# Routing into experts: unread products during the ranks, VectorE's branch and weight steps among the slot choices, the weight gather behind the first gate products

## The diff under test

- TensorE: of the three-pass products of expert 0's first token tile, the third goes ahead of the transposes of the second tile (it stood behind them). Ahead of the ranks six products of 128 x 512 are added whose result nobody reads. The gather of the combine weights (`first_rows(1)`) stands behind pair 0's gate and up products, not ahead of them, and pair 0's `spread_T` behind its chunks and the next group's row places.
- VectorE: it branches right after the counts. `choose0` and the steps that make the combine weights go into the branches; in `sparse` they are issued between the slot choice, the halves of the low rows and the first chunks, and `Steps` is split so that a step can be posted and waited for later.
- ScalarE and VectorE: pair 0's chunk copies stand ahead of the wait for the spread transpose.

```diff
@@ -223,8 +223,14 @@
         self.eng, self.sem, self.n = eng, sem, 0
 
     def __call__(self, instruction):
+        self.post(instruction)
+        self.settle()
+
+    def post(self, instruction):
         self.n += 1
         instruction.then_inc(self.sem, 1)
+
+    def settle(self):
         self.eng.wait_ge(self.sem, self.n)
 
 
@@ -1038,10 +1044,12 @@
                         group_high(3)
                     act.wait_ge(S["unit_done"], RAW_FROM + (2 if p == 0 else 6 * p + 2))
                     A(sg[:, 0:w], PS[:, 0, 0:w], ACT.Silu).then_inc(S["g_silu"], 1)
+                    if p == 0:
+                        chunk(1, 0, DOWN_BANKS[0])
                     act.wait_ge(S["st_mm"], p + 1)
                     A(unread_sum[:, :], PS[:, 1, T:T + P], ACT.Copy, accum_out=slot_w[:, p:p + 1]
                       ).then_inc(S["pair_act"], 1)
-                    if p < 14:
+                    if 0 < p < 14:
                         chunk((p + 2) // 2, 2 * (p % 2), DOWN_BANKS[0])
                     if g < 3 and j == 1:
                         rows_high(g + 1)
@@ -1099,8 +1107,10 @@
 
             act.wait_ge(S["small_read"], 7 + 1)
             crowd = act.value_load(most[0:1, 0:1], min_val=0, max_val=2 * T)
+            done = step.n
             with act.If(crowd <= CROWD):
                 sparse()
+            step.n = done
             with act.Else():
                 every()
 
@@ -1807,6 +1817,10 @@
                 return tile_N(gate_up_at(0, half), t, hT, 4 * half, 4, [[PS[:, b, :] for b in DENSE]], half == 0,
                               half == 1, middle)
 
+            def unread(b, n):
+                for _ in range(n):
+                    mm(PS[:, b, :], hTh[:, 0, 0:P], hTh[:, 0:2, :].rearrange("p k t -> p (k t)"), start=True, stop=True)
+
             def ranks():
 
                 pe.wait_ge(S["rt_done"], 1)
@@ -1833,9 +1847,9 @@
                     product(PS[:, DENSE[0], :], [f(4 + k)[:, 0:P] for f in hT], [s[:, k, :] for s in w], False, k == 3)
 
             logits_and_dense()
-            first_tile((0, 1))
+            first_tile((0, 1, 2))
             to_T_tile(6, 1, hn, 24, 0)
-            first_tile((2, 3))
+            first_tile((3,))
             logits(1).then_inc(S["small_mm"], 1)
             dense(0, 1).then_inc(S["unit_done"], 1)
 
@@ -1886,6 +1900,7 @@
             w = split_unit(gate_up_at(0, 1), 4)
             for k in range(4):
                 if k == 1:
+                    unread(7, 6)
                     ranks()
                 if k == 3:
                     pe.wait_ge(S["hn_lo"], 2)
@@ -2006,7 +2021,6 @@
                     chunk(0, m, FIRST_CHUNK_BANKS[m % 3])
                     if m == 1:
                         rows_T(0)
-                first_rows(1)
                 pe.wait_ge(S["mod_read"], 12)
                 for p in range(EXPERT_PAIRS):
                     g, j = divmod(p, 4)
@@ -2015,7 +2029,10 @@
                         pe.wait_ge(S["ch_dve"], p + 2)
                     last_one = p == EXPERT_PAIRS - 1
                     gate_up(p, (lambda: scattered(p - 1)) if last_one else None)
-                    spread_T(p)
+                    if p == 0:
+                        first_rows(1)
+                    else:
+                        spread_T(p)
                     if p < 14:
                         if j == 2:
                             pe.wait_ge(S["select"], 3 * (g + 1) + 2)
@@ -2027,6 +2044,8 @@
                         if j == 0:
                             pe.wait_ge(S["small_act"], 8 + g + 1)
                             row_places(g + 1)
+                        if p == 0:
+                            spread_T(0)
                         if j == 1:
                             pe.wait_ge(S["small_read"], 10 + g + 1)
                             group_rows(g + 1)
@@ -2783,8 +2802,6 @@
             step(dve.reduce_max(top[:, 1:2], PS[:, 2, 104:108], axis=AX_X))
             step(stt(top[:, 0:1], top[:, 0:1], 2.0, top[:, 1:2], ALU.mult, ALU.max))
             dve.tensor_copy(most[:, :], top[:, 0:1]).then_inc(S["small_read"], 1)
-            for t in range(TT):
-                ts(choose0[:, t, :], slots[:, 0:SLOTS], place[:, t, 0:1], None, ALU.is_equal)
 
             def choose_slots():
 
@@ -2799,31 +2816,40 @@
                    row_pc[:, 8:16].rearrange("p (e o) -> p e o", o=1).to_broadcast([P, 8, SLOTS]), ALU.mult
                    ).then_inc(S["select"], 1)
 
+            def rows_low_half(g, c):
+
+                s = slice(512 * c, 512 * c + 512)
+                dve.wait_ge(S["hn_hi"], 2 + 2 * g + c + 1)
+                tt(rows_lo[:, s], PS[:, ROW_BANKS[c], :], rows_hi[:, s].bitcast(F32), ALU.subtract).then_inc(S["hn_lo"], 1)
+
             def rows_low(g):
 
-                for c, s in halves():
-                    dve.wait_ge(S["hn_hi"], 2 + 2 * g + c + 1)
-                    tt(rows_lo[:, s], PS[:, ROW_BANKS[c], :], rows_hi[:, s].bitcast(F32), ALU.subtract
-                       ).then_inc(S["hn_lo"], 1)
-
-            dve.wait_ge(S["small_mm"], 7 + 1)
-            dve.tensor_copy(row_pc[:, 0:8], PS[:, 1, 384:392]).then_inc(S["small_read"], 1)
-            dve.wait_ge(S["small_read"], 8 + 1)
-            choose_slots()
-            rows_low(0)
-            dve.wait_ge(S["small_act"], 5 + 3)
-            step(ts(rsc[:, 12:14], rsc[:, 10:12], 1.0, None, ALU.add))
-            step(tt(rsc[:, 12:14], rsc[:, 12:14], rsc[:, 4:6], ALU.mult))
-            step(dve.reciprocal(rsc[:, 12:14], rsc[:, 12:14]))
-            step(tt(rsc[:, 10:12], rsc[:, 10:12], rsc[:, 12:14], ALU.mult))
-            o1, o2 = (v.rearrange("p (t n) -> p t n", t=TT) for v in (oh1, oh2))
-            tt(o1, o1, over(rsc[:, 12:14], 32), ALU.mult)
-            step(tt(o2, o2, over(rsc[:, 10:12], 32), ALU.mult))
-            step(tt(oh1, oh1, oh2, ALU.add))
-            for t in range(TT):
-                last = spread_over(comb, t, oh1)
-            last.then_inc(S["rt_done"], 1)
-            dve.wait_ge(S["rt_done"], 2)
+                for c in range(2):
+                    rows_low_half(g, c)
+
+            def second_plus_one():
+                dve.wait_ge(S["small_act"], 5 + 3)
+                return ts(rsc[:, 12:14], rsc[:, 10:12], 1.0, None, ALU.add)
+
+            def whole_sum():
+                return tt(rsc[:, 12:14], rsc[:, 12:14], rsc[:, 4:6], ALU.mult)
+
+            def first_weight():
+                return dve.reciprocal(rsc[:, 12:14], rsc[:, 12:14])
+
+            def second_weight():
+                return tt(rsc[:, 10:12], rsc[:, 10:12], rsc[:, 12:14], ALU.mult)
+
+            def weighted_choice():
+                o1, o2 = (v.rearrange("p (t n) -> p t n", t=TT) for v in (oh1, oh2))
+                tt(o1, o1, over(rsc[:, 12:14], 32), ALU.mult)
+                return tt(o2, o2, over(rsc[:, 10:12], 32), ALU.mult)
+
+            def combine_weights():
+                step(tt(oh1, oh1, oh2, ALU.add))
+                for t in range(TT):
+                    last = spread_over(comb, t, oh1)
+                last.then_inc(S["rt_done"], 1)
 
             def chunk(q, m, bank):
 
@@ -2863,8 +2889,27 @@
 
             def sparse():
 
+                for t in range(TT):
+                    ts(choose0[:, t, :], slots[:, 0:SLOTS], place[:, t, 0:1], None, ALU.is_equal)
+                step.post(second_plus_one())
+                dve.wait_ge(S["small_mm"], 7 + 1)
+                dve.tensor_copy(row_pc[:, 0:8], PS[:, 1, 384:392]).then_inc(S["small_read"], 1)
+                step.settle()
+                step.post(whole_sum())
+                dve.wait_ge(S["small_read"], 8 + 1)
+                choose_slots()
+                step.settle()
+                step.post(first_weight())
+                rows_low_half(0, 0)
+                step.settle()
+                step.post(second_weight())
+                rows_low_half(0, 1)
+                step.settle()
                 chunk(0, 1, FIRST_CHUNK_BANKS[1])
+                step.post(weighted_choice())
                 chunk(0, 3, FIRST_CHUNK_BANKS[0])
+                step.settle()
+                combine_weights()
                 for t in range(TT):
                     dve.wait_ge(S["g_silu"], t + 1)
                     s = slice(256 * t, 256 * t + 256)
@@ -2882,10 +2927,12 @@
                         group_low(3)
                     dve.wait_ge(S["g_silu"], 2 + p + 1)
                     tt(ge[:, 0:w], PS[:, 0, w:2 * w], sg[:, 0:w], ALU.mult).then_inc(S["gu_done"], 1)
+                    if p == 0:
+                        chunk(1, 1, DOWN_BANKS[1])
                     dve.wait_ge(S["pair_act"], 2 * p + 1)
                     wait(dve, S["sc_mm"], 2 * p - 2)
                     ts(spread[p % 2][:, :], PS[:, 1, T:T + P], 0.0, None, ALU.is_gt).then_inc(S["s_ready"], 1)
-                    if p < 14:
+                    if 0 < p < 14:
                         chunk((p + 2) // 2, 2 * (p % 2) + 1, DOWN_BANKS[1])
                     if g < 3 and j == 0:
```

(7 more changed lines are left out.)

## The computation

```python
def hier_moe(h, w_rg, b_rg, w_re, b_re, w_e_gate, w_e_up, w_e_down):
    t = h.reshape(-1, D)
    pg = jax.nn.softmax((t @ w_rg + b_rg).astype(jnp.float32), axis=-1)
    p_top, g_top = lax.top_k(pg, 1)
    oh_g = jax.nn.one_hot(g_top[:, 0], N_GROUPS, dtype=jnp.float32)
    le = (t @ w_re + b_re).astype(jnp.float32).reshape(T, N_GROUPS, EXPERTS_PER_GROUP)
    le_g = jnp.einsum('tge,tg->te', le, oh_g)
    v2, e2 = lax.top_k(le_g, TOPK_IN_GROUP)
    w2 = jax.nn.softmax(v2, axis=-1) * p_top
    comb_e = jnp.sum(w2[..., None] * jax.nn.one_hot(e2, EXPERTS_PER_GROUP, dtype=jnp.float32), axis=1)
    comb = (oh_g[:, :, None] * comb_e[:, None, :]).astype(t.dtype)
    for gi in range(N_GROUPS):
        a = jax.nn.silu(jnp.einsum('td,edf->tef', t, w_e_gate[gi])) * jnp.einsum('td,edf->tef', t, w_e_up[gi])
        y = y + jnp.einsum('tef,te,efd->td', a, comb[:, gi], w_e_down[gi])
```

## Where the time went without the edit

| | |
|---|---|
| median of three runs | 1225.44 us (1225.0 to 1228.66) |
| profiled execution | 1226.99 us, span 1225.2 us |
| TensorE matmul busy | 1203.1 us (98%) |
| VectorE busy | 831.9 us (68%) |
| ScalarE busy | 597.3 us (49%) |
| chain that ended last | TensorE 86%, VectorE 8%, ScalarE 3% |
| DMA in the last seven of 40 slices | 405, then 421 GB/s, and 197 in the last |

### One profiled run, no edit

How to read it: one execution, slowest core, us unless ns; L and a number is a source line. 1 busy time by engine, 2 the same in 40 slices (tenths; PEclk the granted TensorE clock), 3 DMA queues, 4 the chain that set the end, 5 groups by cost and what they waited for, 6 DMA issues and landing times.

```text
span 1225.2 us, 18253 instructions
## 1 busy us (share of the span) xinstructions
PE 1203.1 (98%) x7548; PEld 972.5 (79%) x7548; DVE 831.9 (68%) x1114; ACT 597.3 (49%) x798; POOL 110.7 (9%) x102
## 2 busy tenths in 40 slices
PE   9999999999999999999999999999999999999997
PEld 8999987899999789889999978987987864444442
DVE  6989777777888884787786575686747753444334
ACT  6665896254444375745444445585633422323122
POOL 0000753010000000000000000000710000000000
PEclk9999999999999999999999999999999999999999
DMA  9543334587887654237786545443124789999994
GB/s 367 184 172 138 119 123 148 197 315 273 307 307 273 243 188 157 104 144 272 274 302 213 197 147 209 170 146 113 70 88 166 290 337 405 421 421 421 421 421 197
DMA packets 42311, 289.73 MB, mean 236 GB/s; under 512 B 4685, under 2 KB 5093, under 8 KB 8432
## 3 DMA queue, kind: packets, MB, share of 16 engines
q1 hardware_dynamic: 36400, 252.76, 54.1%
q0 software_dynamic: 5824, 35.74, 7.7%
HBM read 286.38 MB, written 2.11 MB: 235 GB/s over the span
## 4 chain that ended last, share of the span: by engine, by line
PE 86%; DVE 8%; ACT 3%; issue 1%; DMA 1%; POOL 0%; SPq 0%; DVEq 0%; ACTq 0%
PE banks L1113 19%; PE banks L1114 19%; PE banks L1115 19%; PE banks L1920 9%; PE banks L1960 5%; PE banks L1718 2%; DVE w_lo L2105 2%; DVE conv L2163 1%; PE banks L1972 1%; PE banks L1882 1%; PE banks L1188 1%; ACT w_hi L500 1%; PE banks L1316 1%; PE banks L1850 1%; PE banks L1981 1%
## 5 line engine op out<-in xcount | busy, mean ns | idle before, releaser
L2105 DVE TENSOR_TENSOR w_lo<-raw,w_hi 128x2048 fp32r<-128x2048 f32 x142 | 326.2, 2302 | 76.9 <-ACT w_hi L500 76.8
L1113 PE MATMUL banks<-hT_hi,w_hi 128*128 128x256 f32 x1104 | 313.6, 284 | 0.0
L1115 PE MATMUL banks<-hT_hi,w_lo 128*128 128x256 f32 x1104 | 312.3, 283 | 0.0
L1114 PE MATMUL banks<-hT_lo,w_hi 128*128 128x256 f32 x1104 | 312.3, 283 | 0.0
L500 ACT ACTIVATE w_hi<-raw 128x2048 fp32r<-128x2048 f32 x142 | 270.3, 1908 | 14.8 <-DMA raw<-weights 14.8
L1113 PEld LDWEIGHTS banks<-hT_hi,w_hi 128*128 128x128 f32 x1104 | 211.5, 192 | 2.4 <-issue 1.2
L1114 PEld LDWEIGHTS banks<-hT_lo,w_hi 128*128 128x128 f32 x1104 | 211.6, 192 | 1.1
L1115 PEld LDWEIGHTS banks<-hT_hi,w_lo 128*128 128x128 f32 x1104 | 211.6, 192 | 0.0
L1920 PE MATMUL banks<-raw_m,half_group_T 128*64 128x512 f32 (+1 forms) x512 | 109.7, 579 | 0.1
L1113 PE MATMUL banks<-w_hi,act_hi 128*128 128x512 f32 x256 | 100.2, 391 | 0.4 <-DVE act_lo L2326 0.4
L1114 PE MATMUL banks<-w_lo,act_hi 128*128 128x512 f32 x256 | 100.0, 390 | 0.0
(11 more groups left out here) (489 smaller groups left out, 1861.1 us busy)
## 6 DMA issues: line engine op xcount, KB each, us to landing
raw<-weights SPq DMA_DIRECT2D x142, 1024.0 KB, 4.8
raw_m<-weights SPq DMA_DIRECT2D x94, 1024.0 KB, 14.7
mod_raw<-weights POOLq DMA_DIRECT2D x24, 1024.0 KB, 5.1
ln_gain_bias<-ln_rows POOLq DMA_DIRECT2D x4, 1024.0 KB, 6.3
raw<-weights SPq DMA_DIRECT2D x4, 512.0 KB, 7.9
h<-x SPq DMA_DIRECT2D x2, 512.0 KB, 5.1
h<-x POOLq DMA_DIRECT2D x1, 1024.0 KB, 5.6
rms_gain<-rms_rows POOLq DMA_DIRECT2D x2, 512.0 KB, 5.8
```

The lines of the kernel that those rows point to most:

```text
L1113: mm(out, a[0], b[0], start=start, stop=False)
L1114: mm(out, a[0], b[1], start=False, stop=False)
L1115: return mm(out, a[1], b[0], start=False, stop=stop)
L2105: tt(lo[u % RING][:, :], raw[u % RING][:, :], hi[u % RING][:, :].bitcast(F32), ALU.subtract).then_inc(S["w_lo_done"], 1)
```

## Forecast, written ahead of the run

TensorE and VectorE waiting in turn up to the first pair, then TensorE matmuls, were taken to bound it; 2.75 us earlier gate products less 1.87 us of chain gained 0.9 us, giving 1224.5 us, within 1222.3 to 1226.8.

## Timing with the edit

Run time stayed within half a per cent, up by 0.19%.

The changed kernel takes 1229.01 us, median of 20 runs (1226.5 to 1231.01). Twenty runs of the kernel before have a median of 1226.37 us (1225.0 to 1228.66); the ratio is 1.0019, with a 95% interval of 1.0013 to 1.0025. It is slower by some 2.3 us, though by less than 0.3%.

The account below looks back on a forecast made before the run.

Parts of the forecast that it names:

- The third product moved ahead of the transposes brings the logits forward 0.45 us: Router, TensorE: the product moved ahead of the transposes fills an idle stretch, bringing the logits forward by about 0.45 us.
- Six products that nobody reads fill the wait ahead of the ranks, hold the clock and give back 1.4 us: TensorE ahead of the ranks: unread products, about 0.23 us each, fill 1.27 us idle; if clock holds, some 1.4 us back.
- The gate products end 2.75 us earlier: First expert pair: counting all four changes, the gate products end 2.75 us earlier; they took 3.99 us where 3.43 would do.
- The weight gather behind them adds 1.9 us of chain: Behind pair 0's gate products: serial chain from the gather's copy to VectorE's spread; next matmul starts 3.4 us behind, 1.9 new.
- TensorE's waits behind the gate products leave the clock whole: Between the first gate and down products: TensorE idles about 1.4 us; the 0.9 us gain counts no clock loss there.
- the way to the other side: Slower ending: TensorE drops its clock between first gate and down products; a stretch as long as seen gives 1226.3 us.
- slower by over 0.3%: Whole kernel: outcome of a time more than 0.3% above the kernel before, given a chance of 0.04.
- The weight stream moves along and stays ahead: Weight loads: the stream moves with the buffers that are freed and ends some 4 us ahead of the last down products.
- The base: Whole kernel: the time of the kernel before from which the forecast started, 1225.44 us, median of three runs.

## Looking back

### Why the forecast of a small gain was wrong

The main cause of the slowdown is TensorE's clock in pair 0's down product. With the weight gather behind the gate products, TensorE waits there for VectorE, 0.42 and 0.78 us, where it did not wait before; after these two the granted clock falls to 0.50 (1.2 GHz), and behind a third wait of 0.54 us, for ScalarE, which the kernel before had too, the down product takes 4.88 us instead of 3.65. With seven unread matmuls put into those waits, and nothing else altered, the down product took 3.65 us and the kernel 1227.16 us, a ratio of 0.9998 (0.9989 to 1.0007) to the kernel before, where the change took 1229.01 us, a ratio of 1.0019 (1.0013 to 1.0025): about 2.6 us back, all of what the change had lost. (The two ratios come from different rounds, each beside the kernel before.) With the gather put back ahead of the gate products the down product took 3.65 us too, and the kernel 1226.96 us, a ratio of 0.9999 (0.9990 to 1.0008). The executions of the changed kernel say the same among themselves: the three with a mean granted clock of 0.998 took 1226.5 to 1227.75 us, the other seventeen, with 0.995 to 0.997, took 1228.0 to 1231.01 us.

Step by step, with times in the profiles counted from the start of VectorE's last normalized tile, ahead of the router:

- **The third product moved ahead of the transposes brings the logits forward 0.45 us.** Right. They start 2.87 us after VectorE's last normalized tile, and started 3.35 us after it: 0.48 us.
- **Six products that nobody reads fill the wait ahead of the ranks, hold the clock and give back 1.4 us.** They fit, and the row gather's matmuls took 0.39 us instead of 0.63. The size is doubtful. The kernel before with these products alone took 0.9992 (0.9983 to 1.0001) of its time, some 1.0 us less, where its profiled execution reached the down product 1.55 us sooner (25.85 against 27.40). And the changed kernel without them, which waits 1.29 us there, kept its clock in the row gathers as well. I read this so: the low stretch of the profile before falls into some executions only, and I took one execution's loss for every one's. The mean granted clocks fit: of 33 executions of the kernel before, 15 with 0.998 or more have a median of 1226.15 us and 18 with less one of 1227.71 us, and with the unread products all eleven have 0.998 or more and a median of 1226.22 us. These means don't say where in an execution the clock was low.
- **The gate products end 2.75 us earlier.** Nearly: 2.55 us (21.70 against 24.25). They took 3.67 us, where 3.99 was to become 3.43.
- **The weight gather behind them adds 1.9 us of chain.** Right in kind, and the forecast a little short. The transposes of pair 0 start 3.54 us behind the end of the gate products, where I had worked out 3.4, and started 1.41 behind it before, so 2.13 us are given back. What was left at the transposes is 0.42 us, half of the 0.9 I forecast.
- **TensorE's waits behind the gate products leave the clock whole.** This is the step that failed. The sum put nothing for the clock there. A fall was named as the way to the other side, with waits of about 1.4 us and at 1.8 us over the forecast, but had no chance of its own, and "slower by over 0.3%" had 0.04. It happened, with waits of 1.74 us, in the profiled execution with 1.23 us in the down product alone; by the kernel with the waits filled it costs 2.6 us in the median. The profiled one was among the quicker executions of the change (1228.35 us of a median of 1229.01), so its single low stretch shows less than the usual loss. Where the rest of the 2.6 us lies in a slower execution no profile here shows. That it is clock as well is likely: the mean granted clock is 0.9966 over the change's twenty executions and 0.9983 over the eleven with the waits filled, and 0.0017 of 1226 us is, by estimate, 2.1 us of full clock.
- **The weight stream moves along and stays ahead.** Right. It stood still from 1006 to 1008 us, but its last bytes landed near 1207.5 us, and the last down products, which need them, started at 1211.34 us, 3.8 us later, where some 4 was forecast.
- **The base.** The forecast started from the median of three runs, 1225.44 us; of twenty runs it is 1226.37. That took 0.9 us off the forecast with no cause in the change. Two of the three, 1225.44 and 1225.0 us, are also as quick as executions without a low stretch, while the 1.4 us to be given back were read from a profiled execution of 1226.99 us. So a loss was most likely subtracted from a time that did not hold it.

Together: to the forecast of 1224.5 us come 0.9 us of base, 0.7 us of gain that is not there even with the waits filled (0.2 us by the ratio of 0.9998, where 0.9 was forecast) and 2.6 us of clock, which makes 1228.7 us against 1229.01 measured.

Over the unread products alone, the reordering is no gain even at a whole clock. The kernel with only the unread products reached the down product 1.1 us sooner than the changed kernel with its waits filled (25.85 against 26.95 us); in the medians it is 0.7 us, with intervals that overlap. The gate products of the change do end 1.0 us sooner than there, but the transposes follow them by 3.5 us instead of 1.4: the weight gather, VectorE's copy, weigh step and next group's rows had been done before or under the gate products, and now stand behind them; the row places, the spread transpose, ScalarE's sum and VectorE's spread, which stood behind them before too, now wait for these. VectorE's new order also delivers the combine weights later, 19.3 us after the normalized tile with the gather back in its old place, where TensorE waited 1.24 us for them, against 18.1 us with the unread products alone.

The Trainium skill, page "TensorE: Matmul & The Clock Gate", section "Terms", puts the price of a low clock at the throttled time times one minus the granted share. The windows of the changed kernel (0.74, 0.50 and 0.90 over 2 us each) add up to 3.4 us at half clock, and with the 0.54 us that TensorE waited taken off, the rule gives an estimate of 1.4 us; the trace agrees, with 1.23 us in the down product and 0.14 us in the two rows of transposes before it. The same page, Part 1 ("The HAM clock gate"), says of the rise of the clock behind the start of matmul activity that its point varies from run to run. Here it is the fall that varied: in two kernels with the same three waits, the changed one and the one without its products ahead of the ranks, it came 26.2 and 27.5 us after VectorE's last normalized tile, and their down products took 4.88 and 5.35 us.

### What to carry to other kernels

When work is moved out from under long matmuls to behind them, count not only the chain's microseconds but the waits that it leaves on TensorE: two new short ones, 1.74 us with the one that was there, cost more in clock (2.6 us) than the chain did in time (2.1 us). A few unread matmuls in those waits are a cheap test for it, and here took back the loss, though they made no gain of the change. A low stretch of the clock in one profile is one execution's; before crediting its removal, see in the mean granted clocks how many executions have it, and put the fix into the old kernel alone and time that.

### What the runs showed of the hardware

- The clock fell to 0.50 after two waits of 0.42 and 0.78 us (TensorE busy 0.79, then 1.47 of 2.00 us), and stayed whole after a single wait of 1.24 us, with the gather back in its old place, and after one of 1.29 us, without the unread products, where it fell only at the down product; after a nearly equal one of 1.27 us the kernel before had a low stretch in its row gathers. So the longest wait does not tell where it falls.
- Matmuls that nobody reads cost no time in those waits: the down product started 26.95 us after VectorE's last normalized tile with them and 27.11 without.
- Executions of one program differ in their granted clock, and their times with it: of 33 of the kernel before, the 15 with a mean of 0.998 or more have a median of 1226.15 us, the 18 below it one of 1227.71 us.
